# Attention's first and last tiles: output weights asked for later, sample rows transposed by TensorE, banks and statistics in another order

### What is the reference?

```python
def post_block(x, mix, w_out, ln1_w, ln1_b, w_up, w_down, ln2_w, ln2_b):
    x = layer_norm(ALPHA * x + mix @ w_out, ln1_w, ln1_b)
    h = square(relu(x @ w_up))
    return layer_norm(ALPHA * x + h @ w_down, ln2_w, ln2_b)

# for the prompt (8 x 2048 frames) and, with a cache and a state, the sample (16 x 16 frames); D = 1024, D_FF = 4096
rq, rk, rv, rg, sq, sk, sv = split(x @ w_in)          # 4 x 512, then 512, 128, 128 columns
o_ret = retention(rope(rq), rope(rk) / sqrt(128), rv)  # 4 heads of 128
mix = concat(silu(rg) * group_norm(o_ret) * gn_w, swa(rope(sq), rope(sk), sv, sinks))
y = post_block(x, mix, w_out, ...)
```

### What was edited?

The two float32 loads of `w_out` move from GpSimd's queue to ScalarE's, behind the arrival of the last piece of `w_in`, and with them the load of the third prompt tile in transposed form, which goes ahead of them. The loads of the rest of `Wo` and of the norm weights move down GpSimd's program. All four scalings of `w_out` stand in step 2. The sample's mixed rows are transposed by TensorE into bank 7 and copied by VectorE. The projection of step 3 moves before the retention outputs of step 1. At attention's end the last scores go to bank 2, the transposed outputs of step 14 are made at the end of step 15, and the residual and statistics of step 13 are split and moved, with the normalisation that follows.

```diff
-            return 16 * (s // 3 + 1)
+            return 16 * (s // 3 + (s % 3 > 0))
...
-        TR = {"sq0": 1, "sq1": 2, "Pf0": 3, "sq2": 4, "Pf1": 5, "qk0": 6, "qk1": 7, "qk2": 8, "sq16": 9, "P15a": 10, "P15b": 11,
-              "qk16": 12, "o14": 13, "P0": 14, "P1": 15, "o15": 16, "mix": 17, "o16": 18}
+        TR = {n: i + 1 for i, n in enumerate(("sq0", "sq1", "Pf0", "sq2", "Pf1", "qk0", "qk1", "qk2", "mix0", "sq16", "P15a", "P15b",
+                                             "o14", "qk16", "P0", "P1", "o15", "mix", "o16"))}
...
             return 1 - hf if s == NS - 3 else hf
+
+        def sc_bank(s):
+            return 2 if s == NS - 1 else B_SC
...
                     pe.wait_ge(d_qkT[p], n_qkT(s))
-                if s >= 1:
+                if s == NS - 1:
+                    pe.wait_ge(v_tr, TR["o14"])
+                elif s >= 1:
                     pe.wait_ge(v_S, n_kv(s - 1))
-                if s >= 3:
+                if 3 <= s < NS - 1:
                     pe.wait_ge(v_oadd, 2 * (s - 3) + 2)
                 for h in range(4):
-                    ins = pe.matmul(PB[B_SC][0:R, h * 128:h * 128 + R], lhsT=qkT[p][:, 4 + h, 0:R], rhs=qkT[p][:, h, 0:R],
+                    ins = pe.matmul(PB[sc_bank(s)][0:R, h * 128:h * 128 + R], lhsT=qkT[p][:, 4 + h, 0:R], rhs=qkT[p][:, h, 0:R],
                                     start=True, stop=True)
...
                 ins.then_inc(p_o, 1)
+                if s == NS - 1:
+                    pe.wait_ge(v_oadd, 2 * (s - 3) + 2)
                 spans = [(0, 16), (32, 48)] if s == 0 else [(0, 128)]
...
                 elif s == 1:
-                    pe.wait_ge(v_rq, 3)
+                    pe.wait_ge(v_tr, TR["mix0"])
                 if s == 1:
...
             def sample_out_proj():
-                pe.wait_ge(d_mr[0], n_mr(0))
+                pe.wait_ge(v_tr, TR["mix0"])
                 pe.wait_ge(a_wo, 4)
...
                 transposes(B_SWA[1], mix_tm, 128, 4)
+
+            def mix_first():
+                pe.wait_ge(g_mix, 1)
+                pe.wait_ge(v_rq, 3)
+                transposes(7, mix_tm, 64, 4)
...
             qk_first(2)
+            proj_sq(3)
             ret_outputs(1)
+            mix_first()
+            proj_skv(3)
...
                     pe.wait_ge(v_gate, NS)
-                    pe.wait_ge(v_tr, TR["o14"])
+                    pe.wait_ge(v_mask, NS)
                 if grp == 0 and fcs[0] == 0:
...
                 nxt = s + 1 < NS
-                if nxt:
+                if nxt and s >= 3:
                     proj_sq(s + 1)
...
                 if not nxt:
-                    o_last(NS - 3)
                     out_proj(NS - 3, (0,))
...
                     sq_last()
-                if nxt:
-                    out_proj(s - 2)
                 if s == NS - 2:
+                    out_proj(s - 2, (0,))
                     P_next_to_last(0)
                     P_next_to_last(1)
+                    out_proj(s - 2, (1,))
+                    o_last(NS - 3)
                     qk_last()
+                elif nxt:
+                    out_proj(s - 2)
             mlp_up(0, range(0, 4))
...
                     act.wait_ge(a_xb, NS)
+                    act.wait_ge(v_oadd, 2 * (NS - 4) + 1)
                     act.dma_start(out=yacc[:, s - 1, :], in_=xp[(s - 1) * 128:s * 128, :]).then_inc(d_x[s % 3], 16)
...
             sink_exp(1)
+            act.wait_ge(d_win["vg"][1], 16)
+            act.dma_start(out=yacc[:, 2, :], in_=xpt[2]).then_inc(d_xt[1], 16)
+            for i in range(2):
+                act.dma_start(out=yacc[:, 8 + 2 * i:10 + 2 * i, :],
+                              in_=w_out[256 * i:256 * i + 256, :].rearrange("(k p) m -> p k m", p=128)).then_inc(d_wof[i], 16)
             act.wait_ge(d_ctab, 16)
...
                     skv_copies(s + 1)
+                if s == 2:
+                    scale_w_out(range(0, 2))
                 if s >= 2:
                     exps(s, 0)
-                if s >= 3:
+                if 3 <= s < NS - 1:
                     ln_normalise(s - 3)
...
                 next_loads(s)
-                if s <= 2:
-                    scale_w_out(range(2 * s - 2, 2 * s))
+                if s == 2:
+                    scale_w_out(range(2, 4))
                 if s >= 2:
...
                     sink_exp(NS - 1)
+                if fc == 4:
+                    ln_normalise(NS - 4)
             ln_normalise(NS - 3)
...
+            def mix_first_copy():
+                dve.wait_ge(p_tr, TR["mix0"])
+                dve.tensor_copy(mixT[0][:, :, 0:64], PBb[7][:, 0:256].rearrange("p (b q) -> p b q", b=4)).then_inc(v_tr, 1)
+
             def sq_last_copy():
...
                 cm = cm_s.rearrange("p (h n) -> p h n", h=4) if s == 0 else h4(C("cm"))
-                TT(scT[0:R, :, 0:R], h4(PB[B_SC][0:R, :])[:, :, 0:R], cm, op=ALU.mult).then_inc(v_mask, 1)
+                TT(scT[0:R, :, 0:R], h4(PB[sc_bank(s)][0:R, :])[:, :, 0:R], cm, op=ALU.mult).then_inc(v_mask, 1)
...
             def residual(s):
+                residual_adds(s)
+                residual_stats(s)
+
+            def residual_adds(s):
                 t = tile_of(s)
...
                                              op1=ALU.add).then_inc(v_oadd, 1)
+
+            def residual_stats(s):
+                t = tile_of(s)
                 dve.wait_ge(v_oadd, 2 * s + 2)
...
                     dve.wait_ge(g_lrs, s)
-                ln_stats(s, yacc[:, t, :], R)
+                ln_stats(s, yacc[:, t, :], rows_of(t))
...
             values_normalise(0)
+            row_max(1, 1)
             rope_q(0)
-            row_max(1, 1)
             rope_q(1)
...
             state_update(1)
+            mix_first_copy()
             gn_stats(1)
...
                 row_max(s, 0)
-                if s == NS - 1:
-                    residual(NS - 4)
                 if nxt:
...
                 ret_mask(s)
+                if not nxt:
+                    residual_adds(NS - 4)
+                    state_update(s)
                 row_max(s, 1)
...
                     rope_k(s + 1)
-                state_update(s)
+                    state_update(s)
                 gn_stats(s)
...
                     P_next_copy(1)
+                    o_copy(NS - 3)
                     qk_last_copy()
-                    o_copy(NS - 3)
+                elif nxt:
+                    residual(s - 2)
                 else:
-                    residual(s - 2)
+                    residual_stats(NS - 4)
+                    residual(NS - 3)
             values_normalise(NS - 2)
...
                 pool.wait_ge(g_grs, s + 1)
-                if s >= 1:
+                if s == 1:
+                    pool.wait_ge(p_tr, TR["mix0"])
+                elif s >= 2:
                     pool.wait_ge(d_mr[(s - 1) % 3], n_mr(s - 1))
...
             pool.memset(Vr[:, :, :], 1.0).then_inc(g_init, 1)
-            for i in range(2):
-                pool.dma_start(out=yacc[:, 8 + 2 * i:10 + 2 * i, :],
-                               in_=w_out[256 * i:256 * i + 256, :].rearrange("(k p) m -> p k m", p=128)).then_inc(d_wof[i], 16)
-            for g in range(2):
-                pool.dma_start(out=Wo[64 * g:64 * g + 64, 4:8, :],
-                               in_=w_out[512 + g * 256:768 + g * 256, :].rearrange("(r d) m -> d r m", d=64)).then_inc(d_wo, 16)
-            pool.dma_start(out=lnw_b[:, :], in_=ln1w.broadcast_to([128, D])).then_inc(d_ln1, 16)
-            pool.dma_start(out=lnb_b[:, :], in_=ln1b.broadcast_to([128, D])).then_inc(d_ln1, 16)
             pool.wait_ge(d_ctab, 16)
...
             state_scale(0)
+            for g in range(2):
+                pool.dma_start(out=Wo[64 * g:64 * g + 64, 4:8, :],
+                               in_=w_out[512 + g * 256:768 + g * 256, :].rearrange("(r d) m -> d r m", d=64)).then_inc(d_wo, 16)
             gn_rstd(0)
             mix(0)
+            pool.dma_start(out=lnw_b[:, :], in_=ln1w.broadcast_to([128, D])).then_inc(d_ln1, 16)
+            pool.dma_start(out=lnb_b[:, :], in_=ln1b.broadcast_to([128, D])).then_inc(d_ln1, 16)
             gn_rstd(1)
...
             state_scale(NS - 1)
-            ln_rstd(NS - 4)
             sink_logits(NS - 1)
...
             square(0, 2)
-            ln_rstd(NS - 3)
+            ln_rstd(NS - 4)
             for fc in range(3, 8):
...
                     load_down(0, fc - 4)
+                if fc == 5:
+                    ln_rstd(NS - 3)
             for fc in range(8):
...
             sp.wait_ge(d_win["vg"][1], 16)
-            load_xt(3)
             load_rtab(3)
-            mix_transpose(0)
             load_x(0)
...
```

### Where does the old version spend its time?

One profiled execution on the slowest core, in us unless ns is written; L12 is line 12 of the kernel. 1 busy time (PEld: TensorE's weight loads), 2 busy tenths in 40 slices (PEclk: granted clock), 3 DMA queues, 4 the chain that ended last, 5 costly groups with the idle time before them and its releaser, 6 DMA issues.

```text
span 758.5 us, 14588 instructions; the slowest of 8 cores (755.1 to 758.5 us)
## 1 busy us (share of the span) xinstructions
PE 724.9 (96%) x4410; PEld 364.2 (48%) x4410; DVE 383.1 (51%) x943; ACT 276.9 (37%) x612; POOL 439.1 (58%) x554
## 2 busy tenths in 40 slices
PE   5887999999999999999999999999999999999995
PEld 2433455555555545554455554455554445445452
DVE  0376888998899885432221132221122222765756
ACT  1426656665665545252112211112221212433341
POOL 7253688788788887748343433323542223666664
PEclk8999999999999999999999999999999999999998
DMA  9999777789678698633970554100573000111213
GB/s 154 181 241 260 145 145 141 163 181 179 145 173 163 128 115 154 98 67 36 175 117 1 57 73 67 28 1 1 58 108 58 0 1 1 57 56 64 84 57 138
DMA packets 113884, 77.21 MB, mean 102 GB/s; under 512 B 78992, under 2 KB 99024, under 8 KB 113808
## 3 DMA queue, kind: packets, MB, share of 16 engines
q0 software_dynamic: 25776, 27.53, 25.1%
q1 hardware_dynamic: 81984, 32.10, 20.8%
q10 hardware_dynamic: 6048, 16.64, 7.5%
HBM read 71.57 MB, written 9.47 MB: 107 GB/s over the span
## 4 chain that ended last, share of the span: by engine, by line
PE 78%; DMA 12%; DVE 3%; POOL 3%; issue 3%; ACT 1%; DVEq 0%; POOLq 0%; ACTq 0%; SPq 0%
PE pb L892 27%; PE pb L859 27%; PE pb L477 15%; PE pb L728 6%; DMA WA<-w_in 6%; DMA WA<-w_up 3%; DMA x1T<-x1bf 2%; DMA mixT<-mix_tm 1%; PE pb L636 1%; PE pb L678 1%; DVE yacc L1499 1%; POOL WA L1665 1%; DVE ylst L1505 0%; POOL qk_tm L1674 0%; PE pb L869 0%
## 5 line engine op out<-in xcount | busy, mean ns | idle before, releaser
L1887 POOL TENSOR_TENSOR hT<-hr 128x384 bf16<-128x384 bf16 (+2 forms) x160 | 140.5, 881 | 209.2 <-ACT hr L1115 208.5
L859 PE MATMUL pb<-x1T,WA 128*128 128x384 bf16 (+2 forms) x1120 | 201.4, 339 | 3.0 <-DMA x1T<-x1bf 1.6
L1115 ACT ACTIVATE hr<-pb 128x384 bf16<-128x384 f32 (+2 forms) x160 | 82.7, 518 | 283.1 <-PE pb L859 279.4
L477 PE MATMUL pb<-WA,xT 128*128 128x512 bf16 (+1 forms) x768 | 168.4, 366 | 2.6 <-ACT v L1064 1.5
L1499 DVE TENSOR_TENSOR yacc<-yacc,pb 128x512 f32<-128x512 f32 x90 | 61.7, 686 | 193.2 <-PE pb L892 193.1
L859 PEld LDWEIGHTS pb<-x1T,WA 128*128 128x128 bf16 x1120 | 108.5, 98 | 93.6 <-issue 7.4
L892 PE MATMUL pb<-WB,hT 128*128 128x512 bf16 x512 | 113.0, 379 | 0.0
L892 PE MATMUL pb<-WA,hT 128*128 128x512 bf16 x512 | 113.0, 379 | 0.0
L477 PEld LDWEIGHTS pb<-WA,xT 128*128 128x128 bf16 x768 | 71.3, 98 | 73.8 <-issue 9.2
L892 PEld LDWEIGHTS pb<-WA,hT 128*128 128x128 bf16 x512 | 50.1, 98 | 59.7
L892 PEld LDWEIGHTS pb<-WB,hT 128*128 128x128 bf16 x512 | 50.1, 98 | 59.7
(11 more groups left out here) (180 smaller groups left out, 791.9 us busy)
## 6 DMA issues: line engine op xcount, KB each, us to landing
yacc<-xp ACTq DMA_DIRECT2D x16, 512.0 KB, 6.2
y_p<-yacc SPq DMA_DIRECT2D x15, 512.0 KB, 2.7
WA<-w_up POOLq DMA_DIRECT2D x14, 512.0 KB, 11.6
yacc<-xpt ACTq DMA_DIRECT2D x13, 512.0 KB, 5.1
WA<-w_in POOLq DMA_DIRECT2D x4, 1024.0 KB, 33.4
WA<-w_down POOLq DMA_DIRECT2D x8, 512.0 KB, 7.4
WB<-w_down POOLq DMA_DIRECT2D x8, 512.0 KB, 8.2
yacc<-w_out POOLq DMA_DIRECT2D x2, 1024.0 KB, 47.6
```

Of the source, the lines that this page charges most:

```text
L477: ins = pe.matmul(PB[bank_of(s, name)][proj_rows(s, name), 0:c1 - c0], lhsT=x_of(s)[:, kc, 0:R], rhs=w_in_sb(name)[:, kc, :], start=(kc == ...
L859: ins = pe.matmul(PB[up_bank(fc)][:, 0:ncol], lhsT=wup(bi, fc // 2)[:, kc, fc % 2 * 128:fc % 2 * 128 + 128], rhs=x1T[b][:, kc, :], start=( ...
L1115: act.activation(hr[n % 2][:, 0:ncol], PB[up_bank(fc)][:, 0:ncol], AF.Relu).then_inc(a_hr, 1)
L1887: TT(hT[u % 2][:, fc, 0:ncol], hr[n % 2][:, 0:ncol], hr[n % 2][:, 0:ncol], op=ALU.mult).then_inc(g_hT, 1)
```

### How long did it take before?

| | |
|---|---|
| time, median of 3 runs | 759.97 us (759.29 to 761.06) |
| the profiled execution's own time | 760.0 us |
| its span on the slowest core | 758.5 us |
| TensorE busy | 724.9 us (96%) |
| VectorE, ScalarE, GpSimd busy | 383.1, 276.9, 439.1 us |
| TensorE busy from 60 to 70 us, from 100 to 200 us | 5.92 of 10, 100 of 100 us |
| granted TensorE clock from 60 to 80 us, from 80 to 360 us | about 0.91, 1.00 |
| share of the DMA engines' time used, 40 to 80 us | 0.97 or more |

### Did it help?

The kernel now needs 1.1% more time.

The change made the kernel slower: 768.38 us (median of 4 runs, 766.73 to 770.12) against 759.63 us, a ratio of 1.0112 with a 95% interval of 1.0082 to 1.0142. The profiled execution took 766.73 us, its slowest core 765.2 us; the other cores lie between 758.6 and 764.4 us.

A forecast was written before the change was run, and what follows sets the result against it. TensorE, busy 96% of the span, was taken to bound almost all of the kernel. Gains of 3.9 + 0.7 + 0.4 less 0.5 us for extra transposes and issues made 4.5 us, so 755.5 us; range 753 to 758.5 us.

The forecast's parts named there:

- The four waits around the third prompt tile: TensorE, 50 to 90 us: waits of 1.5, 1.0 and 0.8 us go and half of 1.1 us, together 3.9 us.
- the 1.5 and 1.0 us I read: TensorE's waits behind the late third prompt tile: 1.5 us for the value copy, 1.0 us for the projection; both were to go.
- the wait for the state that I put at 0.7 us: A later wait fed by GpSimd's wait for the transposed sample rows; 0.7 us of gain was given for the waits it feeds.
- GpSimd's 7.33 us wait for the sample's transpose: GpSimd's wait for the transposed sample rows goes; of the later waits it feeds, 0.7 us was counted as gain.
- The end gives 0.4 us net: Attention's end, around 280 to 300 us: the 0.9 us wait for the transposed outputs goes, 0.4 us net.
- the up weights' wait: Attention's end: a 0.5 us wait right behind the one for the transposed outputs, said to swallow part of that gain.
- The other side: Four output-weight scalings in one ScalarE stage, 4.4 us, and later-requested weights: waits costing 5.5 us would give 761 us; slower 0.06.

### Why was the prediction wrong?

The forecast was 755.5 us, 4.5 us faster; measured was 8.8 us slower (768.4 against 759.6, ratio 1.0112). The main cause is a collision on the DMA engines at 67 to 88 us. The change asks for the first norm's weights at 60.6 us and no longer at 14, so that they land at 76 and 79 us, not 70 and 75; and by having TensorE transpose the sample's rows it lets SyncE's other transposes start up to 5 us earlier, into those loads and into the two tiles that ScalarE loads at the same time. The transposes of step 3's queries took 15.3 us instead of 2.3 on the slowest cores, and TensorE waited 5.2 us for them and for the keys' on the mean of the cores and 7.5 on the slowest. With only the norm loads asked for early again the wait was gone and the kernel took 1.0047 times the time before; with only the sample's rows transposed by DMA again, the loads as late as ever, it was gone too, at 1.0048. So both sides are needed for the loss in full. The norm loads are not the whole of the other side: with all moved loads early and attention's old end, transposes and tiles alone still met on four of eight cores, and TensorE waited 2.0 to 5.1 us there. How the loss divides between the norm loads and the tiles is open.

Point by point:

- *The four waits around the third prompt tile were to give 3.9 us.* Three went as forecast (0.9, 0.8 and 0.2 us on the mean of the cores). The fourth, for the normed values `on`, was to halve from 1.1 us and grew to 2.7. The products ahead of it came earlier, but `on` is made by a chain of VectorE (state copy, statistics, gate) that began at 61.6 us, behind the products of the same step, and ended only 2.2 us earlier than before. The first scores of step 2 begin 1.9 us earlier, and by its second scores the lead is gone (71.1 us against 70.7). I added up waits that end at one later point without asking when that point itself can come. The numbers were also those of one core: the 1.5 and 1.0 us I read were 0.9 and 0.2 on the mean, and the wait for the state that I put at 0.7 us was 2.9 (it is gone in the changed kernel, so that the 5.2 us wait for the transposes came in its place).
- *GpSimd's 7.33 us wait for the sample's transpose goes, and feeds at most 0.7 us of gain.* It went. This is the step that failed: I priced what the wait delays on TensorE, and not what it kept apart. It had held SyncE's next transposes back until the loads were through: they began at 72.6 us on the mean, 3.8 us behind the request for the input tile, and begin at 67.3 now, 2.1 us ahead of it. The norm loads I did not price at all, as nobody needs their data until much later.
- *The end gives 0.4 us net, the up weights' wait swallowing part.* The old waits there went (0.9, 0.5 us), and 1.6 us were won by the first up product; the up weights took nothing. But between the first up and the first down product 3.1 us were lost. The up products now begin 2 us earlier against the work of GpSimd and VectorE: GpSimd's mix of step 15 starts 2.6 us ahead of them, not 4.5, and the last exponentials, which stand in ScalarE's program ahead of the first relu, start 2.1 us behind the first up product, not 1.0. TensorE has two banks for these products and waits for the relus. With the last row maximum moved ahead of the state update the 1.2 us wait was gone; with attention's old end put back the relu waits fell from 2.8 to 0.2 us. Part of the loss is a second wait for a transpose by DMA: GpSimd's last mix stands 1.2 us for one on the mean, and did not before. The new end costs 1.5 us net on the mean of the cores. Putting the old one back brought 3.3 us by the ratios (1.0112 to 1.0069), and 1.5 us where all loads were early as well (1.0057 to 1.0037); in both pairs the intervals overlap. Where the start was mended the new end cost more: with the sample's rows transposed by DMA again the last mix waited 3.0 us, and 36.5 us passed from the first up to the first down product, against 34.9 in the changed kernel and 31.8 before; with only the norm loads early, on another chip, it was 4.1 and 37.6 us.
- *The other side was to come from the scaling of the output weights, at 761 us.* That wait is 0.3 us on the mean in the changed kernel (0.7 with only the norm loads early, and up to 2.5 on one core there). The direction was right and the way wrong.
- *Range and chances.* 84% for faster rested on TensorE having slack that only these waits filled; it named no shared resource.

With the loads early and the old end together the ratio is still 1.0037. The first steps' chain through `on` and the remaining transposes among loads account for it in part (scores of step 4 at 100.7 us against 99.4); how much each takes was not tried. With only the start mended, by all loads early or by the sample's rows transposed by DMA, the kernel was 1.3 or 1.7 us ahead of the one before at the first up product and 2.3 or 3.0 us behind at the first down product, so what it still lost came at the end. What 4.4 us at step 4 on the mean and 5.2 us of mean span leave to the 8.8 us measured is spread: the slowest core lies 3.2 us above the mean, against 1.7 us before; and the profiled execution, at 766.7 us, was the fastest of the four.

### What carries over to other kernels?

A wait that is removed frees an engine that then issues its next DMAs earlier: ask what these will meet, and list every load that the same change moves, with its issue and landing, even those whose data nobody waits for. Loads that are not urgent can stand behind the urgent ones only if nothing latency-bound, such as a transpose by DMA in a step of 15 us, comes in their place; put them where no such chain runs. And sum waits only up to the next point that another engine's chain sets, on the mean of the cores and not on one.

### What did the runs show of the hardware?

A transpose by DMA of a 64 x 512 block took 2.3 us to land with few loads beside it and 15.3 us beside two norm loads of 512 KB, one input tile and one tile of x on two other queues and the transposes ahead of it on its own; all of them got slower together (the input tile 14.0 us, against 6.2 before). Issuing got slower with them: one transpose of the same queue held it for 8.8 us, where it took 1.3. The DMA engines were busy all the time (a share of 1.16 to 1.27 from 70 to 90 us) but moved only 174 GB/s. The Trainium skill, "DMA: Bandwidth & Descriptors", section "Issuing engines are not separate DMA queues", says that DMAs of ScalarE, SyncE and GpSimd run on the same 16 engines and interleave whoever started them; this trace agrees, with 2.3 and 15.3 us for the same transpose.

Two loads that spread one row of 4 KB over 128 partitions took 15.5 and 17.6 us to land, as long as 512 KB of input tile in the same traffic (14.0 us): small in HBM, they are as large as any tile on the queue.
